# Order of work at four seams of a two-layer encoder kernel on eight cores

**Profile.** How to read it: one execution, slowest core, us unless ns; L and a number is a source line. 1 busy time by engine, 2 the same in 40 slices (tenths; PEclk the granted TensorE clock), 3 DMA queues, 4 the chain that set the end, 5 groups by cost and what they waited for, 6 DMA issues and landing times.

```text
span 798.5 us, 13625 instructions; the slowest of 8 cores (791.6 to 798.5 us)
## 1 busy us (share of the span) xinstructions
PE 737.2 (92%) x4272; PEld 351.4 (44%) x4272; DVE 448.9 (56%) x710; ACT 370.5 (46%) x650; POOL 179.8 (23%) x285
## 2 busy tenths in 40 slices
PE   2799899999999999999999999779999999999993
PEld 1434454444445555555444444234444444444441
DVE  3455525999963555555132223246777777777764
ACT  2454234665776333333021111356665666656662
POOL 2234001210312445333121211212112111121111
PEclk9899999999999999999999999989999999999997
DMA  8863646000000445605776341423343343433422
GB/s 155 226 222 42 98 80 106 0 1 1 1 0 1 80 80 80 107 2 185 213 198 115 57 87 32 87 56 58 73 97 70 96 84 74 95 72 91 89 58 92
DMA packets 74421, 67.09 MB, mean 84 GB/s; under 512 B 60384, under 2 KB 60896, under 8 KB 74352
## 3 DMA queue, kind: packets, MB, share of 16 engines
q1 hardware_dynamic: 67232, 43.28, 21.2%
q0 software_dynamic: 7120, 22.94, 17.5%
HBM read 66.41 MB, written 8.39 MB: 94 GB/s over the span
## 4 chain that ended last, share of the span: by engine, by line
PE 82%; DVE 5%; DMA 4%; ACT 4%; issue 4%; DVEq 0%; POOL 0%; ACTq 0%; POOLq 0%; SPq 0%
PE ps L151 82%; DVE HT L174 3%; ACT PTG L154 2%; DVE OB L163 1%; DMA XS<-xa 1%; DMA WBG<-wbg 1%; DMA W1o<-wo 1%; DMA KT<-QKB 1%; ACT ORAW L158 1%; ACT JUNK L154 1%; DMA X<-xb 0%; ACT SQ L154 0%; DVE SA L163 0%; DMA HT<-YB 0%; DVEq L140 0%
## 5 line engine op out<-in xcount | busy, mean ns | idle before, releaser
L151 PE MATMUL ps<-HT,WUG 128*128 128x512 bf16 (+1 forms) x640 | 130.6, 358 | 0.0
L154 ACT ACTIVATE PTG<-ps 128x1024 bf16<-128x1024 f32 x96 | 95.9, 1019 | 0.5 <-PE ps L151 0.5
L151 PE MATMUL ps<-HT,WBG 128*128 128x512 bf16 (+1 forms) x320 | 77.3, 391 | 10.0 <-DVE HT L174 9.6
L151 PEld LDWEIGHTS ps<-HT,WUG 128*128 128x128 bf16 x640 | 61.0, 98 | 54.4
L163 DVE TENSOR_TENSOR X<-ps,X 128x512 f32<-128x512 f32 x36 | 24.8, 692 | 87.9 <-PE ps L151 72.1
L151 PE MATMUL ps<-WO0B,YB 128*128 128x512 bf16 x288 | 68.0, 379 | 0.0
L151 PE MATMUL ps<-WO0A,YA 128*128 128x512 bf16 x288 | 68.0, 379 | 0.0
L163 POOL TENSOR_TENSOR M<-M,UC 128x512 f32<-128x512 f32 (+1 forms) x40 | 46.2, 1156 | 82.2 <-DVE M L174 69.0
L151 PE MATMUL ps<-HT,WP 128*128 128x512 bf16 (+1 forms) x320 | 64.0, 359 | 0.0
L151 PE MATMUL ps<-WV,HT 128*128 128x512 bf16 x288 | 63.3, 379 | 0.0
L151 PE MATMUL ps<-W1q,HT 128*128 128x512 bf16 x256 | 61.8, 386 | 0.0
(11 more groups left out here) (109 smaller groups left out, 1059.4 us busy)
## 6 DMA issues: line engine op xcount, KB each, us to landing
X<-xp SPq DMA_DIRECT2D x18, 512.0 KB, 8.2
XS<-xa SPq DMA_DIRECT2D x16, 512.0 KB, 7.4
out<-OB SPq DMA_DIRECT2D x15, 512.0 KB, 2.7
WUG<-wug POOLq DMA_DIRECT2D x8, 512.0 KB, 7.5
WBG<-wbg POOLq DMA_DIRECT2D x8, 256.0 KB, 7.1
WXT<-wxt POOLq DMA_DIRECT2D x4, 512.0 KB, 14.7
WV<-wv POOLq DMA_DIRECT2D x4, 512.0 KB, 5.6
WO0A<-wo POOLq DMA_DIRECT2D x4, 512.0 KB, 10.4
```

Of the source, the lines that this page charges most:

```text
L151: self.op('pe', lambda e: e.matmul(out, lhsT, rhs, start=start, stop=stop), reads, writes, signal)
L154: self.op('act', lambda e: e.activation(out=out, in_=in_, func=func, **kw), reads, writes)
```

**Timings so far.**

- time, median of 3 runs: 800.25 us (799.74 to 800.9)
- profiled execution, its own time: 800.07 us
- its span on the slowest core: 798.5 us
- spans of the eight cores: 791.6 to 798.5 us
- busy, TensorE matmuls (PE): 737.2 us (92%)
- busy, VectorE (DVE): 448.9 us (56%)
- busy, ScalarE (ACT): 370.5 us (46%)
- busy, GpSimd (POOL): 179.8 us (23%)

**Task.**

```python
# layer 0
h = rms_norm(x, norm_0)
a_u, a_v, a_gate, b_x, b_gate = split(h @ w_in_0)        # five parts of 1024
ya = spatial_gating_mixer(a_u, a_v, ...) * silu(a_gate)  # chunks of 128 positions
yb = multiscale_pool_mixer(b_x, ...) * silu(b_gate)
x = x + concatenate([ya, yb]) @ w_out_0
# layer 1
h = rms_norm(x, norm_1)
q, k, v, gate = split(h @ w_in_1)                        # 16 heads, 4 key/value heads of 64
q, k = partial_rope(q), partial_rope(k)
y = windowed_gqa(q, k, v, sink_1) * silu(gate)           # |i - j| <= 128
x = x + y @ w_out_1
out = rms_norm(x, final_norm)
```

**Modification.** Four things move. (1) In the first stage the norm of groups 2 to 4 is issued one gate earlier. (2) The projections for the start of attention are issued further ahead between layer 0's output tiles 15 to 18; the load of the weight half `o1` moves from behind tile 18 into the first attention tile, and the two halves of every such load have keys and semaphores of their own. (3) The squaring of a finished output tile leaves `b_out` and is issued in the next attention tile, behind its third block of scores (`b_fst`). (4) The last tile normalizes by groups of four heads, transposes on TensorE instead of by DMA, issues the final scaling of tile 16 (`b_fin`) ahead of its own end, and keeps its sum in `X1`.

```diff
-    for c, kcs in enumerate(((0, 1, 2), (3, 4, 5), (6, 7))):
-        put(1, c, *sqs(2, *kcs))
-    put(1, 3, lambda: n_col(2))
-    put(1, 5, lambda: n_bc(2), *hs(2, *range(8)))
+    put(0, 7, *sqs(2, 0, 1, 2, 3))
+    put(1, 0, *sqs(2, 4, 5, 6, 7))
     for j in (3, 4):
-        for i, (a, b) in enumerate(((j - 2, 6), (j - 2, 7), (j - 1, 0), (j - 1, 1))):
+        for i, (a, b) in enumerate(((j - 2, 5), (j - 2, 6), (j - 2, 7), (j - 1, 0))):
             put(a, b, *sqs(j, 2 * i, 2 * i + 1))
-        put(j - 1, 3, lambda j=j: n_col(j))
-        put(j - 1, 5, lambda j=j: n_bc(j), *hs(j, *range(8)))
+    for j in (2, 3, 4):
+        put(j - 1, 2, lambda j=j: n_col(j))
+        put(j - 1, 4, lambda j=j: n_bc(j), *hs(j, *range(8)))
...
-            S.dma('pool', W1[nm][:, 4 * h:4 * h + 4, :], src[:, 4 * h:4 * h + 4, :], writes=[f'w1{nm}'], sem=f'w1{nm}')
+            S.dma('pool', W1[nm][:, 4 * h:4 * h + 4, :], src[:, 4 * h:4 * h + 4, :], writes=[f'w1{nm}_{h}'], sem=f'w1{nm}_{h}')
...
-            load_w1('o1', grp_keys('ya', 4))
+            S.alias(['w1o1_0', 'w1o1_1'], grp_keys('ya', 4))
...
-        if nb == 1:
-            b_st[f'f{Tq}'] = norm_stats(ob[:], obk)
+
+    def b_fst(Tq):
+        b_st[f'f{Tq}'] = norm_stats(OB[Tq % 2][:], f'ob{Tq % 2}')
...
+    def b_ytr_last(g):
+        p, pk = proj_bank()
+        pt = p.bitcast(BF16)
+        for c in range(2):
+            S.tr(pt[:, c * 128:(c + 1) * 128], YB1[:, g * 256 + c * 128:g * 256 + (c + 1) * 128], IDENT[:], [f'yl{g}'], [pk],
+                 signal=(c == 1))
+        S.copy('act', HT1[1][:, 2 * g:2 * g + 2, :].rearrange("p c q -> p (c q)"), pt[:, 0:256], [pk], ['ht11', f'ytl{g}'])
...
     b_h(1)
+    b_htr(1)
     out0_tile(15)
     b_s(15)
-    b_htr(1)
     b_h(2)
+    b_kv(1)
+    b_htr(2)
+    b_ktr(1)
     out0_tile(16)
     b_s(16)
-    b_kv(1)
-    b_htr(2)
     b_h(3)
-    out0_tile(17)
-    b_ktr(1)
+    b_htr(3)
     b_kv(2)
-    b_htr(3)
-    b_h(4)
     b_q(2, 0)
     b_q(2, 1)
+    b_ktr(2)
+    b_qtr(2)
+    out0_tile(17)
     b_s(17)
-    b_ktr(2)
+    b_h(4)
     b_htr(4)
-    b_qtr(2)
+    b_kv(3)
+    b_ktr(3)
     out0_tile(18)
+    b_s(18)
     load_late(18)
-    b_kv(3)
-    b_s(18)
-    b_ktr(3)
...
         b_sc(Tq, 0, 2)
+        if Tq > 3:
+            b_fst(Tq - 2)
...
+        if Tq == 2:
+            load_w1('o1', None)
+        if last:
+            b_norm_last(0)
+            b_norm_last(1)
+            b_av(Tq, 2)
+            b_out(Tq - 1, 1)
+            b_norm_last(2)
+            b_av(Tq, 3)
+            b_ytr_last(0)
+            b_ytr_last(1)
+            b_ytr_last(2)
+            b_norm_last(3)
+            b_out_last(0)
+            b_out_last(1)
+            b_out_last(2)
+            b_fin(Tq - 2)
+            b_ytr_last(3)
+            b_fst(Tq - 1)
+            b_out_last(3)
+            b_fin(Tq - 1)
+            b_end()
+            break
```

More of the change, by code:

```diff
@@ L151, in mm, with tr @@
         self.op('pe', lambda e: e.matmul(out, lhsT, rhs, start=start, stop=stop), reads, writes, signal)
+    def tr(self, out, in_, ident, reads, writes, signal=True):
+        self.op('pe', lambda e: e.transpose(out, in_, ident), list(reads) + ['ident'], writes, signal)
     def act(self, out, in_, func, reads, writes, **kw):
@@ L245, in build @@
     BSC = C.at("BSC", [128, 8], F32)
+    EDGEat = C.base + C.off
     EDGE = C.at("EDGE", [128, 4, 16], F32)
@@ L651, in load_w1 @@
     def load_w1(nm, old):
-        S.alias([f'w1{nm}'], old)
+        if old:
+            S.alias([f'w1{nm}_{h}' for h in range(2)], old)
         src = d_w1[W1N.index(nm)] if nm in W1N else d_wo1[int(nm[1])]
         for h in range(2):
-            S.dma('pool', W1[nm][:, 4 * h:4 * h + 4, :], src[:, 4 * h:4 * h + 4, :], writes=[f'w1{nm}'], sem=f'w1{nm}')
+            S.dma('pool', W1[nm][:, 4 * h:4 * h + 4, :], src[:, 4 * h:4 * h + 4, :], writes=[f'w1{nm}_{h}'], sem=f'w1{nm}_{h}')
     r = region('WG')
     G1 = r.at("G1", [128, D], F32)
+    IDENT = Region(nc, EDGEat, 256).at("IDENT", [128, 128], BF16)
     r = region('L')
@@ L694, in build @@
     S.dma('sp', SIN[:], d_sin[:, :, :], writes=['sin'], sem='c_sin')
+    S.alias(['ident'], ['edge'])
+    S.dma('pool', IDENT[:], d_ident[:, :], writes=['ident'], sem='c_idb')
     S.dma('pool', MK[:], d_mk[:, :, :, :], writes=['mk'], sem='c_mk')
@@ L766, in b_proj @@
         for kc in range(8):
-            S.mm(p[:, :], HTt[:, kc, :], W1[nm][:, kc, :], kc == 0, kc == 7, [htk, f'w1{nm}'], [pk])
+            S.mm(p[:, :], HTt[:, kc, :], W1[nm][:, kc, :], kc == 0, kc == 7, [htk, f'w1{nm}_{kc // 4}'], [pk])
         return p, pk
@@ L854, in b_out @@
         for c in range(8):
-            S.mm(p[:, :], YT[:, c, :], W1[f'o{nb}'][:, c, :], c == 0, c == 7, ['yt', f'w1o{nb}'], [pk])
+            S.mm(p[:, :], YT[:, c, :], W1[f'o{nb}'][:, c, :], c == 0, c == 7, ['yt', f'w1o{nb}_{c // 4}'], [pk])
         S.tt('dve', ob[:, nb * 512:(nb + 1) * 512], p[:, :], X1[:, Tq - 1, nb * 512:(nb + 1) * 512],
              ALU.add, [pk, f'x1_{Tq}'], [obk])
-        if nb == 1:
-            b_st[f'f{Tq}'] = norm_stats(ob[:], obk)
+    def b_fst(Tq):
+        b_st[f'f{Tq}'] = norm_stats(OB[Tq % 2][:], f'ob{Tq % 2}')
     def b_fin(Tq):
@@ L865, in b_fin, with b_norm_last, b_out_last, b_end @@
         S.dma('sp', out[(Tq - 2) * 128:(Tq - 1) * 128, :], ob[:], reads=[obk], writes=[f'out{Tq}'], sem=f'out{Tq % 2}')
[L867 to L877, removed]
+    def b_norm_last(g):
+        hs = slice(g * 4, g * 4 + 4)
+        cs = slice(g * 256, (g + 1) * 256)
+        sgk = f'sg1_{g // 2}'
+        S.tt('dve', DEN[:, hs], ORAW[:, hs, 64], ESK[:, hs], ALU.add, [f'oraw{g}', 'esk'], [f'den{g}'])
+        S.op('dve', lambda e: e.reciprocal(out=DEN[:, hs], in_=DEN[:, hs]), [f'den{g}'], [f'den{g}'])
+        S.tt('dve', ORAW[:, hs, 0:64], ORAW[:, hs, 0:64], DEN[:, hs].unsqueeze(2).broadcast_to([128, 4, 64]),
+             ALU.mult, [f'oraw{g}', f'den{g}'], [f'oraw{g}'])
+        S.tt('dve', YB1[:, cs].rearrange("p (h d) -> p h d", h=4), ORAW[:, hs, 0:64],
+             SG[1][:, cs].rearrange("p (h d) -> p h d", h=4), ALU.mult, [f'oraw{g}', sgk], [f'yl{g}', f'y1_{g // 2}'])
+    ps_last = []
+    def b_ytr_last(g):
[5 more added lines that the diff above has]
+        S.copy('act', HT1[1][:, 2 * g:2 * g + 2, :].rearrange("p c q -> p (c q)"), pt[:, 0:256], [pk], ['ht11', f'ytl{g}'])
+    def b_out_last(g):
+        if not ps_last:
+            ps_last.extend((PB[i], f'pb{i}') for i in (0, 1))
+        for nb, (p, pk) in enumerate(ps_last):
+            for c in range(2 * g, 2 * g + 2):
+                S.mm(p[:, :], HT1[1][:, c, :], W1[f'o{nb}'][:, c, :], c == 0, c == 7, [f'ytl{g}', f'w1o{nb}_{c // 4}'], [pk])
+    def b_end():
+        ob = X1[:, 16, :]
         parts = []
-        for nb, (p, pk) in enumerate(ps):
+        for nb, (p, pk) in enumerate(ps_last):
             cs = slice(nb * 512, (nb + 1) * 512)
@@ L884, in b_out_last @@
             parts.append((st, stk))
+        (st, stk), (s2, s2k) = parts
+        S.ts('pool', st, st, 1.0 / D, EPS, ALU.mult, ALU.add, [stk], [stk])
         for nb in range(2):
@@ L887, in b_out_last @@
             S.tt('dve', TGB[nb][:], ob[:, cs], GF[:, cs], ALU.mult, [f'obl{nb}', 'gf'], [f'tgb{nb}'])
-        (st, stk), (s2, s2k) = parts
-        S.tt('pool', st, st, s2, ALU.add, [stk, s2k], [stk])
-        rstd_from_sumsq(st, stk)
+        S.stt(st, s2, 1.0 / D, st, ALU.mult, ALU.add, [stk, s2k], [stk])
+        S.tt('pool', st, st, MHALF[:, 0:1], ALU.pow, [stk, 'mhalf'], [stk])
         rows = slice(15 * 128, 16 * 128)
@@ L961, in build @@
         b_av(Tq, 1)
-        if not last:
-            b_g(Tq, 1)
+        if Tq == 2:
[21 more added lines that the diff above has]
+            break
+        b_g(Tq, 1)
         b_norm(Tq, 0)
-        if last:
-            b_ytr_last(0)
-        elif prev:
+        if prev:
             b_out(Tq - 1, 0)
@@ L975, in build @@
         b_norm(Tq, 1)
-    b_ytr_last(1)
-    b_fin(16)
-    b_out_last()
     S.wait_all('sp', [f'out{Tq}' for Tq in range(2, 18)] + ['out17b'])
```

**Estimate beforehand.** TensorE was taken to bound the kernel, busy for 737 of 798.5 us, so only its waits could be won. The terms 10 + 11 + 6 + 3 = 30 us off 800.25 gave 770 us, range 763 to 779.

**Effect.** Change in run time: -2.5%.

The changed kernel takes 780.88 us (median; 780.22 to 781.01) against 800.58 us of the kernel before on the same chip: a ratio of 0.9749, 95% interval 0.9731 to 0.9767, or some 20 us less. The profiled execution took 780.22 us, with a span of 778.6 us on its slowest core.

What follows compares the result with a forecast made beforehand.

Steps and rivals of the forecast that it cites:

- the attention tiles: Attention tiles: with the square behind the third score pair, TensorE's 15 waits for an exponential (10.5 us) go; about 10 us.
- the gate stage: First stage: a third gate of cover, some 1.9 us, for normalized activations in three groups; about 6 us of 9.6 us waits.
- The other two, the start of attention: Layer 0 to attention: earlier keys of tile 3 and the moved load end 10.0 us of waits; 10 us plus about 1.
- the end of the kernel: Last tile: DMA transpose waits (5.0 us) go; tile 16's final scaling holds the last residual add to about 788; 3 us.
- The strongest rival named: Attention tiles: later square delays query copies and scores, 1.2 us for 0.71 per tile, rest wins nothing; 807 us; slower 0.04.

**Why the prediction was wrong.**

The forecast was 770 us, 30 us less than before, with 763 to 779 us as its range; 780.88 us was measured, 20 us less. Of its four terms two came, those of the attention tiles and of the gate stage, and by the traces they make the whole gain (10.1 and 9.8 us, of which 0.9 us lie in code at the start that did not change). The other two, the start of attention and the end of the kernel, gave 1.6 us and a loss of 1.7 us in place of 11 and 3.

**What made the kernel faster.** Two waits of TensorE were taken away, and undoing either alone gives its price. With the squaring of a finished tile put back ahead of the next tile's exponentials, the kernel took 790.47 us, 9.6 us more, and the wait of 0.71 us at the third score pair was back in 15 places (10.5 us). The forecast had 10 us for it. A query tile takes 15.9 us in place of 16.7 us, and the square found room later in the tile, as forecast. With the old plan of the first stage alone the kernel took 789.45 us, 8.6 us more; the forecast had 6 us. That term was sized by one more gate of cover for three groups, 1.9 us each; not counted was that TensorE also ran slower matmuls behind two of the three longer waits. In the old trace the mean granted clock is 0.91 from 55 to 74 us and 0.92 from 99 us to the end of the stage, behind the waits of the third group and the last (1.00 behind the one between); in the new trace it is 1.00 from 52 us on.

**The step that failed: "which covers their transpose, and the load moves away. Gain 10 us, and about 1 us".** The step was this: the keys of tile 3 are made earlier, so their transpose is hidden, and the load of the weight half `o1`, which had held up GpSimd, goes elsewhere. The keys are covered as said. But the load did not move away from the transposes, it moved in front of another one: its first 512 KB half is now issued 0.04 us before the transpose of the queries for tile 3 and its second half right behind, and that transpose lands after 11.2 us. TensorE waits 6.7 us for it and then runs tile 3 at its lower clock for a while, 2.2 us longer than before. By the two traces the start of attention, query tiles 2 and 3, gained 1.6 us (3.7 less 2.2) in place of 11. That the load is the cause is shown: with the load left out the kernel took 770.94 us, and with the load kept, but issued 9 us earlier, 770.13 us; in both the query transposes land in 3 to 4 us and the wait is gone.

Issuing the load earlier was worth some 10.7 us, 8.9 us of them at the start of attention and 1.7 us at the end of the kernel, where TensorE then ran at full clock. That this is just the gap between 780.88 us and the forecast of 770 is luck: the start of attention fell 9.4 us short of its term and the end 4.7 us, while the first stage gave 3 to 4 us more than its 6.

The sign was in the trace of the kernel before. Its chain of work has this row for the key transpose that TensorE waited for:

```profile
517.80 5.16 DMA KT<-QKB
```

It was issued 0.95 us behind a half of the same load (516.85), and took more than twice the 2.3 us that the two key transposes ahead of the load took. The prediction took the wait for the load's order on GpSimd's queue alone, and never asked what the moved load would run beside.

The Trainium skill has a rule that bears on it, on the page "DMA: Bandwidth & Descriptors", sections "Queues, rings and completion order" and "Issuing engines are not separate DMA queues": transfers issued from different engines run on the same DMA engines, which take turns between the queues packet by packet. The traces agree as far as they show: a transpose that SyncE issues into a load of GpSimd's lands after 11.2 us, and after 3.7 us when the load is out of the way. The taking of turns itself is in no trace here.

**The other term that failed: the end, "Gain 3 us".** The DMA transposes and their waits went, as said, and yet the stretch from tile 17's first scores to the end became 1.7 us longer (31.85 against 30.20 us). With the old end alone put back, the kernel took 778.08 us: the new end gained nothing, and by the traces it costs 1 to 2 us, which the spread of the times neither confirms nor rules out. Two things take the gain back. The final scaling of tile 16, now ahead of the last adds on VectorE, was forecast to let the last of them start 3 us earlier than before (22.75 us behind the tile's first scores), with no time allowed for the statistic that this scaling needs. In the run ScalarE squares tile 16 only behind the copy of the last transposed group, VectorE idles 5.11 us for the result, and the first of the two adds of tile 17 starts 2.3 us after TensorE has ended, 24.0 us behind the first scores. With that scaling moved behind the adds, they started 2.6 us earlier in the tile, though only 1.3 us of it reached the end. And twelve matmuls of the last output projection ran at the lower clock, 4.43 us in place of 2.75 us. The row of this stretch in the changed kernel (its length, the busy time of each engine, the mean granted clock as the third figure from the end, DMA share, GB/s):

```profile
762.00:767.00 5.00, 4.67 (x16) 1.81 (x16) 2.21 (x4) 0.50 (x2) 0.00 (x0) 0.66 0.26 105
```

The clock is 0.66, a mix of the levels of 1.2 and 2.4 GHz, after TensorE had waited 1.20 and 1.24 us between the transposes. With the load of `o1` issued earlier the same waits are there, and seven of the eight cores ran these twelve matmuls in 2.75 us; in the changed kernel one of eight did. In the profiled executions the two kernels without the collision (load left out, load earlier) have 13 of 16 cores at 2.75 us here, and the four with the collision and the new end 3 of 32. So the collision and the slow end go together; how one reaches the other over some 220 us is not shown.

The strongest rival named, 807 us because the later square would delay queries and scores by 1.2 us per tile, did not come: no wait of that kind is left in the tiles.

**What to carry to other kernels.**

When a load is moved off a critical wait, look at what is issued beside its new place: a small transfer that the next stage needs can land several times later behind a large one, also when another engine issued that one. A DMA that takes twice its usual time in the old trace is the warning. And an instruction placed ahead of the final ones on its engine must have its operand ready by then; follow the operand's chain (here a square behind a copy behind the last matmuls), not only its own duration.

**What the runs showed of the hardware.**

The landing time of a small DMA transpose went from 2.3 us (keys) or 3.1 to 3.7 us (queries) to 6.4 and 11.2 us when the two 512 KB halves of a load that converts float32 to bfloat16 were under way, and its lateness followed the load when that was moved.

GpSimd's power of 128x1 elements took 0.55 us alone and 1.46 us beside VectorE's scaling of 128x1024, which has two inputs in SBUF; it ended at 773.33, after the scaling's end at 772.92. The Trainium skill, "SBUF — State Buffer", section "Who interferes with whom", says that a VectorE instruction with two SBUF inputs contends with a GpSimd instruction that reads SBUF; this row agrees.

The same twelve matmuls of the end took 2.75 us on one core of the changed kernel and 4.21 to 4.44 us on its other seven, in one execution; the share of cores at full clock changed from kernel to kernel (seven of eight with the earlier load, none with the old plan of the first stage).
